# Weights as pre-tiled input with 16 KB rows, first x tiles normed one by one

**Profile.** How to read it: one execution, slowest core, us unless ns; L and a number is a source line. 1 busy time by engine, 2 the same in 40 slices (tenths; PEclk the granted TensorE clock), 3 DMA queues, 4 the chain that set the end, 5 groups by cost and what they waited for, 6 DMA issues and landing times.

```text
span 2027.2 us, 26751 instructions; the slowest of 8 cores (2013.3 to 2027.2 us)
## 1 busy us (share of the span) xinstructions
PE 1791.7 (88%) x8888; PEld 809.7 (40%) x8888; DVE 737.6 (36%) x1026; ACT 941.8 (46%) x1807; POOL 96.2 (5%) x114
## 2 busy tenths in 40 slices
PE   1786667888889999999999998898899999999998
PEld 1333333434334444444444443333334444444443
DVE  2336640101115731415233225565528514232332
ACT  2435548676778821405132344666658513222221
POOL 1000000000001000000000001111100000000000
PEclk8888878877789999999999998898859999999999
DMA  9999999999010144544545500000113445454542
GB/s 229 126 119 105 109 140 107 102 104 107 9 63 14 63 177 156 166 157 167 187 145 188 176 25 18 1 1 0 63 41 126 160 163 187 150 204 146 189 164 104
DMA packets 84982, 235.94 MB, mean 116 GB/s; under 512 B 9569, under 2 KB 57842, under 8 KB 66802
## 3 DMA queue, kind: packets, MB, share of 16 engines
q1 hardware_dynamic: 30738, 178.35, 25.6%
q0 software_dynamic: 54112, 55.89, 24.3%
HBM read 267.53 MB, written 62.39 MB: 163 GB/s over the span
## 4 chain that ended last, share of the span: by engine, by line
PE 71%; ACT 10%; DVE 9%; issue 7%; DMA 3%; DVEq 0%; ACTq 0%; POOL 0%; SPq 0%; POOLq 0%
PE psum L805 22%; PE psum L774 20%; PE psum L700 5%; PE psum L650 4%; PE psum L685 3%; PE psum L888 2%; DMA waf_sb<-w_in 2%; ACT arena L1009 2%; DVE arena L1468 2%; PE psum L910 2%; DVE x_tm L1647 1%; PE psum L659 1%; PE psum L537 1%; PE psum L838 1%; ACT arena L1188 1%
## 5 line engine op out<-in xcount | busy, mean ns | idle before, releaser
L774 PE MATMUL psum<-hT,wbuf 128*128 128x512 bf16 x2048 | 448.7, 380 | 2.1 <-DVE arena L1554 2.1
L805 PE MATMUL psum<-wbuf,mixT 128*128 128x512 bf16 x2048 | 443.3, 379 | 0.0
L805 PEld LDWEIGHTS psum<-wbuf,mixT 128*128 128x128 bf16 x2048 | 200.4, 98 | 241.6
L774 PEld LDWEIGHTS psum<-hT,wbuf 128*128 128x128 bf16 x2048 | 200.0, 98 | 240.9 <-issue 5.1
L1209 ACT ACTIVATE ftmp<-psum 128x512 f32<-128x512 f32 x256 | 152.1, 598 | 262.9 <-PE psum L774 261.1
L1577 DVE TENSOR_TENSOR mixT<-ftmp 128x512 bf16<-128x512 f32 x256 | 176.3, 692 | 247.4 <-ACT ftmp L1209 247.3
L1157 ACT ACTIVATE arena<-psum,ncum_p 128x512 bf16<-128x512 f32 (+1 forms) x320 | 181.0, 626 | 18.1 <-PE psum L685 9.3
L700 PE MATMUL psum<-arena 128*128 128x512 bf16 (+1 forms) x320 | 136.2, 431 | 53.9 <-DVE mixT L1532 33.8
L685 PE MATMUL psum<-arena 65*128 65x512 bf16 (+1 forms) x320 | 125.9, 424 | 0.6 <-issue 0.2
L748 PE MATMUL psum<-wbuf,mixT 128*128 128x512 bf16 x512 | 116.9, 384 | 1.0 <-issue 1.0
L1532 DVE TENSOR_TENSOR mixT<-psum,ftmp 64x512 bf16<-64x512 f32 x32 | 22.0, 688 | 260.3 <-ACT ftmp L1168 260.3
(11 more groups left out here) (169 smaller groups left out, 1903.0 us busy)
## 6 DMA issues: line engine op xcount, KB each, us to landing
wbuf<-wsb SPq DMA_DIRECT2D x140, 1024.0 KB, 5.1
wsb<-w_up POOLq DMA_DIRECT2D x16, 1024.0 KB, 42.5
wsb<-w_dn POOLq DMA_DIRECT2D x16, 1024.0 KB, 42.3
x_tm<-x SPq DMA_DIRECT2D x16, 512.0 KB, 20.1
wsb<-w_in POOLq DMA_DIRECT2D x8, 1024.0 KB, 38.9
xsp<-x_tm SPq DMA_DIRECT2D x15, 512.0 KB, 8.2
x_tm<-xsp SPq DMA_DIRECT2D x15, 512.0 KB, 15.1
out<-x_tm POOLq DMA_DIRECT2D x12, 512.0 KB, 7.1
```

The lines of the kernel that those rows point to most:

```text
L774: ins = e.matmul(banks[(2, 0, 1)[f % 3]][:, :], lhsT=wb(i)[:, c, tok(f % 4)], rhs=hT[:, c, blk(n)], start=(c == 0), stop=(c == 7))
L805: ins = e.matmul(banks[4 + t4][:, :], lhsT=uT[:, f, tok(t4)], rhs=wb(i)[:, f8, :], start=(fg == 0 and f8 == 0), stop=(fg == 3 and f8 == 7))
```

**Timings so far.**

| what | value |
| --- | --- |
| runs | 2024.53, 2028.64, 2175.67 us; median 2028.64 |
| profiled execution, its own time | 2028.75 us |
| span in its trace, slowest core | 2027.2 us |
| spans of the eight cores | 2013.3 to 2027.2 us |
| TensorE busy | 1791.7 us, 88% of the span |
| ScalarE busy / VectorE busy | 941.8 us, 46% / 737.6 us, 36% |
| GpSimd's DMA queue (q0) | 54112 packets, 55.89 MB, 24.3% of 16 engines |
| SyncE's DMA queue (q1) | 30738 packets, 178.35 MB, 25.6% of 16 engines |

**Task.**

```python
for layer in range(2):
    h = rmsnorm(x, norm_w[layer, 0])
    if layer == 0:
        proj = h @ w_in_even          # 1024 x 3096: GLA q,k | v | r | gate a (16 cols), FoX q | k | v, f (8 cols)
        mix = concat([gla(...), fox(...)]) @ w_out_even
    else:
        proj = h @ w_in_odd           # 1024 x 2560
        mix = concat([chunk_attention(...), rglru(...)]) @ w_out_odd
    x = x + rmsnorm(mix, norm_w[layer, 1])
    h = rmsnorm(x, norm_w[layer, 2])
    x = x + rmsnorm(square(relu(h @ w_up[layer])) @ w_dn[layer], norm_w[layer, 3])
```

**Patch.** All large weights come as one input of pre-tiled [128, 4096] float32 tiles, laid out on the host, so that each partition's row of a tile is one stretch of 16 KB in place of eight stretches of 2 KB. The 24 gate columns come as a small input of their own, [128, 192], in one transfer in place of two. The first four tiles of x have a semaphore each, and are squared, rooted and scaled one at a time. A square on a small tile runs ahead of x on ScalarE. The small constants (idf, wa_aug, gnw, fbf) are issued behind x tiles 4 to 7, and VectorE takes the two of them that it uses (wa_f, fbf_p) after the first block.

```diff
+FIRST = [("w_in0", None, 0, 0), ("w_in0", None, 0, 1024), ("w_in0", None, 0, 512)]
+TILES = CONV + FIRST
-    din("w_in0", [D, 3096])
+    wt_d = din("wt", [len(TILES), 128, 4096])
+    waf_d = din("waf", [128, 8 * 24])
...
             def x_tile(tt):
-                e.dma_start(out=x_tm[:, tt, :], in_=x_d[tok(tt), :]).then_inc(s_x[tt // 4], 16)
+                e.dma_start(out=x_tm[:, tt, :], in_=x_d[tok(tt), :]).then_inc(s_x0[tt] if tt < 4 else s_x[tt // 4], 16)
...
             norm_w(wpr0, 0, 0, "wpr")
+            for tt in range(4, 8):
+                x_tile(tt)
             e.dma_start(out=idf[:, :], in_=consts_d[0:8, 0:8]).then_inc(S["idf"], 16)
...
-            for tt in range(4, NT):
+            for tt in range(8, NT):
                 x_tile(tt)
...
-            def cast(dst, c0, cols, sem):
-                src = dram["w_in0"][:, c0:c0 + cols].rearrange("(k p) n -> p k n", p=128)
-                e.dma_start(out=dst, in_=src).then_inc(sem, 16)
+            def cast(i, first):
+                sem, val = w_at(i)
+                e.dma_start(out=wb(i)[:, :, :].rearrange("p k n -> p (k n)"), in_=wt_d[len(CONV) + first]).then_inc(sem, 16)
             def convert(i):
-                src = src[r0:r0 + D, c0:c0 + 512].rearrange("(k p) n -> p k n", p=128)
...
-                e.dma_start(out=wsb[i].rearrange("p (k n) -> p k n", k=8), in_=src).then_inc(s_cv[i % 4], 16)
+                e.dma_start(out=wsb[i], in_=wt_d[i]).then_inc(s_cv[i % 4], 16)
             e.dma_start(out=cb16[:], in_=consts_d[:, :]).then_inc(S["cb"], 16)
-            cast(wb(LQK)[:, :, :], 0, 512, w_at(LQK)[0])
-            cast(waf[:, :, 0:16], 1536, 16, S["fw"])
-            cast(wb(LR)[:, :, :], 1024, 512, w_at(LR)[0])
-            cast(waf[:, :, 16:24], 3088, 8, S["fw"])
-            cast(wb(LV)[:, :, :], 512, 512, w_at(LV)[0])
+            cast(LQK, 0)
+            e.dma_start(out=waf[:, :, :], in_=waf_d[:, :].rearrange("p (k n) -> p k n", k=8)).then_inc(S["fw"], 16)
+            cast(LR, 1)
+            cast(LV, 2)
...
-                pe.wait_ge(S["fw"], 32)
+                pe.wait_ge(S["fw"], 16)
...
             def x_in(n):
+                if n == 0:
+                    for tt in range(4):
+                        act.wait_ge(s_x0[tt], 16)
+                        pre_squares(0, 0, tt, x_tm[:, tt, :], junk0[tt % 2])
+                        pre_root(0, 0, tt, tt + 1)
+                    return
...
+            act.wait_ge(S["warm"], 1)
+            e.activation(out=ys0[:, :], in_=ys0[:, :], func=AF.Square).then_inc(S["warm"], 1)
+            act.wait_ge(S["warm"], 2)
             x_in(0)
...
             def x_block(n):
                 for t4 in range(4):
-                    pre_scale(0, 0, 4 * n + t4, n + 1)
+                    pre_scale(0, 0, 4 * n + t4, PL[0, 0, 4 * n + (t4 if n == 0 else 0)])
...
+            e.memset(ys0[:, :], 1.0).then_inc(S["warm"], 1)
             e.memset(a_aug[0:32, :], 1.0).then_inc(S["aones"], 1)
             e.memset(S32[:, :, :], 0.0).then_inc(S["s32z"], 1)
+            x_block(0)
             dve.wait_ge(S["waf"], 16)
             e.tensor_copy(out=wa_b[0:17, :], in_=wa_f[0:17, :]).then_inc(S["wab"], 1)
             dve.wait_ge(S["fbf"], 16)
             e.tensor_scalar(out=fbf_p[:, :], in0=fbf_p[:, :], scalar1=-1.0, scalar2=None, op0=ALU.mult).then_inc(S["fbn"], 1)
-            x_block(0)
```

More of the change, by code:

```diff
@@ L54 @@
                 LOADS.append(CV_DN[_l] + 4 * _m + _f)
+TILES = CONV + FIRST
 PRE = {(0, 0): 0, (0, 2): 16, (1, 0): 32, (1, 2): 48}
 POST = {(0, 1): 0, (0, 3): 16, (1, 1): 32, (1, 3): 48}
-SEMS = ("cb idf waf fw wab aones s32z gnw fbf fbn lf1 lf2 scan cum8 ct ncum wpo wpr "
+SEMS = ("warm cb idf waf fw wab aones s32z gnw fbf fbn lf1 lf2 scan cum8 ct ncum wpo wpr "
         "ps pl pr hx tp he os0 ob os ol orr m0 m1 xu od od2 "
@@ L95, in build_program @@
     fbf_d = din("fbf", [8, 1])
-    din("w_out0", [D, D])
-    din("w_in1", [D, 2560])
     rel34_d = din("rel34", [128, 8 * 2 * 128])
@@ L106, in build_program @@
     lam_d = din("lam", [128, 4])
-    din("w_out1", [D, D])
-    din("w_up", [2, D, 4 * D])
-    din("w_dn", [2, 4 * D, D])
     out_d = nc.dram_tensor("out", [T, D], F32, kind="ExternalOutput").ap()
@@ L138, in build_program @@
         s_cv = [st.enter_context(nc.semaphore("s_cv%d" % i)) for i in range(4)]
+        s_x0 = [st.enter_context(nc.semaphore("s_x0%d" % i)) for i in range(4)]
         s_x = [st.enter_context(nc.semaphore("s_x%d" % i)) for i in range(NB)]
@@ L418, in pool_program @@
             pool = Eng(e)
-            def cast(dst, c0, cols, sem):
-                src = dram["w_in0"][:, c0:c0 + cols].rearrange("(k p) n -> p k n", p=128)
-                e.dma_start(out=dst, in_=src).then_inc(sem, 16)
+            def cast(i, first):
+                sem, val = w_at(i)
+                e.dma_start(out=wb(i)[:, :, :].rearrange("p k n -> p (k n)"), in_=wt_d[len(CONV) + first]).then_inc(sem, 16)
             def convert(i):
-                name, l, r0, c0 = CONV[i]
-                src = dram[name] if l is None else dram[name][l]
-                src = src[r0:r0 + D, c0:c0 + 512].rearrange("(k p) n -> p k n", p=128)
                 if i >= 4:
                     pool.wait_ge(s_cv[i % 4], 16 * (i // 4))
-                e.dma_start(out=wsb[i].rearrange("p (k n) -> p k n", k=8), in_=src).then_inc(s_cv[i % 4], 16)
+                e.dma_start(out=wsb[i], in_=wt_d[i]).then_inc(s_cv[i % 4], 16)
             e.dma_start(out=cb16[:], in_=consts_d[:, :]).then_inc(S["cb"], 16)
-            cast(wb(LQK)[:, :, :], 0, 512, w_at(LQK)[0])
-            cast(waf[:, :, 0:16], 1536, 16, S["fw"])
-            cast(wb(LR)[:, :, :], 1024, 512, w_at(LR)[0])
-            cast(waf[:, :, 16:24], 3088, 8, S["fw"])
-            cast(wb(LV)[:, :, :], 512, 512, w_at(LV)[0])
-            for n in range(NB):
+            cast(LQK, 0)
+            e.dma_start(out=waf[:, :, :], in_=waf_d[:, :].rearrange("p (k n) -> p k n", k=8)).then_inc(S["fw"], 16)
+            cast(LR, 1)
+            cast(LV, 2)
+            for t4 in range(4):
+                pool.wait_ge(s_x0[t4], 16)
+            for n in range(1, NB):
                 pool.wait_ge(s_x[n], 64)
@@ L1543, in update @@
                 if (l, j) == (1, 1) and tt >= X0:
-                    dve.wait_ge(s_x[tt // 4], 64 + 16 * (4 - X0) if tt < 4 else 128)
+                    dve.wait_ge(s_x[tt // 4], 16 * (4 - X0) if tt < 4 else 128)
                 e.scalar_tensor_tensor(out=x_tm[:, tt, :], in0=tmp[tt % 4], scalar=ysr[:, k:k + 1], in1=x_tm[:, tt, :], op0=ALU.mult, op1=ALU.add).then_inc(S["xu"], 1)
@@ L1755, in build_program @@
         for n in range(NB):
-            PL[0, 0, 4 * n] = n + 1
+            PL[0, 0, 4 * n] = n + 4
+        for t4 in range(4):
+            PL[0, 0, t4] = t4 + 1
         for s, lj in enumerate(((0, 2), (1, 0), (1, 2))):
             for tt in range(NT):
-                PL[lj + (tt,)] = NB + NT * s + tt + 1
+                PL[lj + (tt,)] = NB + 3 + NT * s + tt + 1
         PL_X = {(0, 2): POST[0, 1], (1, 0): POST[0, 3], (1, 2): POST[1, 1]}
@@ L1800, in _layout_inputs @@
     cwl = np.ascontiguousarray(cw.reshape(4, 4, 128).transpose(2, 1, 0)).reshape(128, 16)
+    win0 = f(inp["w_in_even"])[0]
+    w = {"w_in0": win0, "w_out0": f(inp["w_out_even"])[0], "w_in1": f(inp["w_in_odd"])[0], "w_out1": f(inp["w_out_odd"])[0],
+         "w_up": f(inp["w_mlp_up"]), "w_dn": f(inp["w_mlp_down"])}
+    wt = np.empty((len(TILES), 128, 4096), np.float32)
+    for i, (name, l, r0, c0) in enumerate(TILES):
+        m = w[name] if l is None else w[name][l]
+        wt[i] = m[r0:r0 + D, c0:c0 + 512].reshape(8, 128, 512).transpose(1, 0, 2).reshape(128, 4096)
+    waf = np.concatenate([win0[:, 1536:1552], win0[:, 3088:3096]], axis=1).reshape(8, 128, 24).transpose(1, 0, 2)
     shared = {
@@ L1803, in _layout_inputs @@
         "consts": _consts(),
-        "w_in0": f(inp["w_in_even"])[0],
+        "wt": wt,
+        "waf": np.ascontiguousarray(waf).reshape(128, 192),
         "wa_aug": np.ascontiguousarray(np.concatenate([f(inp["gla_w_a_up"])[0], f(inp["gla_b_a"])[0][None, :]], axis=0)),
@@ L1807, in _layout_inputs @@
         "fbf": f(inp["fox_b_f"])[0].reshape(8, 1),
-        "w_out0": f(inp["w_out_even"])[0],
-        "w_in1": f(inp["w_in_odd"])[0],
         "rel34": rel34,
@@ L1818, in _layout_inputs @@
         "lam": _pc(f(inp["lru_lambda"])[0], 4),
-        "w_out1": f(inp["w_out_odd"])[0],
-        "w_up": f(inp["w_mlp_up"]),
-        "w_dn": f(inp["w_mlp_down"]),
     }
```

**Estimate beforehand.** The prediction took the kernel's start to be bound by transfers, the rest by TensorE and its feeders. Only the second block's 17 us counted: 2028 - 17 = 2011, predicted as 2010 us, range 1998 to 2024.

**After the run.** Change in run time: +3.6%.

The changed kernel takes 2103.73 us (median) against 2028.59 us: a ratio of 1.0363, with a 95% interval of 1.0318 to 1.0409. It is slower by 75 us between the medians, where 17 us less was forecast. Its profiled execution took 2095.11 us, with a span of 2093.6 us on the slowest core, 66.4 us longer than before.

What follows compares the result with a forecast made beforehand.

Steps and rivals of the forecast that it cites:

- The wait of 15 us for the gate columns: At L522 TensorE had idled 15.01 us for the second gate-column transfer; waf and LR should now land well before 35 us.
- x tiles 4 to 7 would land as before: Start: second block's scaling, at 34.57 before, follows these tiles (29.60); its transposes come near 36 to 37, not 53.66: 17 us.
- The lead: After the start, blocks follow each other without transfers, so whatever the start gains shifts the rest, about once.
- The first block would come up to 8 us earlier: Start: single-tile norming, early table load (1.28 us) and late constants advance it by up to about 8 us from 21.59; nothing counted.
- I count nothing for faster conversion: Weight conversion: getting faster gains nothing in the sum, as its tiles are needed long after they land.
- The strongest way to the slower side: Start: long weight rows take engine turns from x's 4 KB rows; tiles 4 to 7 land about 60; time near 2040 us.

**Why the prediction was wrong.**

The main cause of the slowdown of 75 us is the length of the pieces in which the weights are converted. Laid out in tiles, the conversions (GpSimd's copies of the weights to bf16 in DRAM, in the background) run together into pieces of 64 KB float32, each holding a DMA engine for about 4.7 us in place of 0.16 us. SyncE's loads at the start of FoX (two weight tiles and the norm weights, 24 packets on each engine) share the engines; they then take 4.25 us a packet in place of 1.36 us, and TensorE stands still for 17.1 us (a weight tile) and 68.7 us (rows of 1 KB at the end of that queue). Merged conversions alone, put into the old kernel, gave 2104.82 us with nearly the same two waits (16.9 and 68.7 us). Cut into 2 KB pieces again, everything else of the change kept, the kernel took 2024.62 us, 0.2% below the old one measured beside it. Between them the time follows the piece:

| piece, float32 | conversion's time on an engine | SyncE's packet, each of 24 | wait for the rows | time |
| --- | --- | --- | --- | --- |
| 2 KB, old kernel | 0.16 us | 1.36 us | none | 2028.59 us |
| 2 KB, tiled input | 0.16 us | 1.71 us | 5.0 us | 2024.62 us |
| 16 KB | 1.2 us | 1.85 us | 14.2 us | 2035.61 us |
| 32 KB | 2.3 us | 2.75 us | 40.0 us | 2059.73 us |
| 64 KB, the change | 4.7 us | 4.25 us | 68.7 us | 2103.73 us |

(The second column is the piece's time: the share of GpSimd's queue x 16 engines x 120 us, between 130 and 250 us, over the number of pieces, which is the bytes over the piece's bf16 size. The third is the stretch from the first issue to the last landing, over 24. The time of 32 KB and the waits are those of one execution.) Halving the conversions in flight left waits of 67.6 and 17.3 us, so it is the piece and not the depth of the queue. The fit is not exact: a packet of SyncE's queue took 0.9 pieces at 64 KB, 1.2 at 32 KB and 1.6 at 16 KB; with 2 KB pieces its queue ran empty within the stretch, so that the average says little there. The Trainium skill, in "DMA: Bandwidth & Descriptors", section "Queues, rings and completion order", says that each engine goes round the queues that have work, one packet at a time. The growth from 1.85 to 4.25 us a packet with the piece agrees with it; that a packet is one merged piece here is an inference.

Point by point:

- The wait of 15 us for the gate columns would go, and LR would be there: right. They landed at 20.4 and 29.5 us, and both were used without a wait in the changed kernel.
- x tiles 4 to 7 would land as before, at 29.60, and the second block would start 17 us earlier: wrong. They landed at 42.09, and the second block's transposes came 5.2 us earlier. The lead was to be a shift of all the rest, but it shrank: 4.4 us at the end of the fourth block (its last gate columns at 124.1 in place of 128.5), and 1.5 us at the end of GLA (its last matmul of L634, then L636, at 267.3 in place of 268.8; 3.3 us in the mean of the eight cores). The step that failed took two landings from two different orders: the faster weights and the old time of x. With the casts in short pieces as well, x came at 30.02 and TensorE waited 12.31 us for LR instead, and the kernel took 2026.72 us. The DMA engines are full there (a share of 0.96 over the first 50 us in the changed kernel, 1.00 with the short casts), so one is paid for by the other.
- The first block would come up to 8 us earlier, though nothing was counted for it: wrong. Its scaling began at 28.21 in place of 21.59, because the norm weights came late.
- "I count nothing for faster conversion: its tiles are needed long after they land": this is the step that cost the prediction. It put the conversions at nothing because of when their tiles are needed, and TensorE indeed waited for no conversion. It did not ask what else moves on the same engines while they are converted. The conversions ran on until about 494 us, over the start of FoX, and cost TensorE the waits of 17.1 and 68.7 us there, 85.8 us together; they themselves got hardly faster (112 GB/s before, 116 after).
- The strongest way to the slower side named the mechanism, long rows taking the turns of another queue, but only for x at the start, and priced it at 2040 us. It was not followed to the next place where TensorE depends on that queue, and the row length was read off the diff as 16 KB; with pieces of 16 KB the kernel took 2035.61 us.

The sum closes in the two traces, each of its slowest core. FoX's first matmul with the rows (L685, then L687) moves from 288.2 to 368.1 us, 79.9 later: 85.8 us of new waits, less the lead of 1.5 us, less 4.2 us that the old kernel waited there for VectorE (L650) and the changed one did not, which makes 80.1. From there to the output projection it takes 327.0 us in place of 338.1 (to 695.1 and 626.3), so 11.1 us come back. From the output projection to the end it is 1398.5 us in place of 1400.9. Together 79.9 - 11.1 - 2.4 = 66.4 us, the difference of the spans.

Most of the 11.1 us belong to the core shown and not to the change. Two of the old kernel's cores, this one among them, took 338 us for that stage, with a mean granted TensorE clock of 0.72 and 0.73 between 400 and 550 us (a mean over its two levels, 1.2 and 2.4 GHz); its other six took 323.5 to 329.9 us, with 0.84 to 0.88. The eight cores of the changed kernel took 322.0 to 327.0 us, with 0.86 to 0.91.

**What to carry to other kernels.**

A background transfer is not free merely because its result is needed late: look for the small transfers that TensorE waits for while it runs, and count what stands in their queue times the length of a background piece. This is a first estimate: here 24 x 4.7 = 113 us, where 102 were measured, but with 16 KB pieces 24 x 1.2 = 29 us, where 44.5 were. The size of a piece is what source and destination have in one run together, not the row in the shape: a fully contiguous tile can go as far longer pieces than its rows, and an order of rows that keeps neighbours apart cuts them again. Here a bulk stream from DRAM to DRAM got no more bytes per second from long pieces, and everything beside it got slower.

**What the runs showed of the hardware.**

- The rate hardly depended on the conversions' piece between 2 KB and 64 KB float32: 112 to 118 GB/s for all transfers together between 130 and 250 us with four in flight, and 119 GB/s with 64 KB pieces and only two in flight.
- The number of packets fell from 12304 to 731 in the same 120 us, and GpSimd's queue held the engines just as long (96.7% and 96.5%): few packets are no sign of a light load.
- A copy of 1 KB took 9.6 us to land in the kernel before and 108.9 us in the changed one (medians, 240 to 372 us). Most of that was spent behind the larger transfers ahead of it in its queue: the copies were issued from 271.9 us on, and the norm weights before them landed at 353.5.
